# A trunk layer on eight cores: twelve merge-gate projection tiles moved from the projection into the scans

### What does this kernel compute?

```python
def mixer(u, lp, ssd_s0, ml_C0, ml_n0, ml_m0):
    proj = u @ lp['w_in']
    z, xbc, dt_raw, q, k, v, o, i_raw, f_raw, gates = _split(proj, IN_SPLITS)
    xbc = jax.nn.silu(dwconv1d(xbc, lp['ssd_conv_w'], lp['ssd_conv_b']))
    ...
    y_f, s_f = ssd_chunked(xs, dt[:, :, 0], A[0], Bm, Cm, ssd_s0[:, 0])
    y_b, s_b = ssd_chunked(_flip(xs), _flip(dt[:, :, 1]), A[1], _flip(Bm), _flip(Cm), ssd_s0[:, 1])
    ...
    y_ssd = y @ lp['w_o_ssd']
    ...
    y_ml = hm @ lp['w_o_ml']
    g_ssd, g_ml = _split(gates, (D_MODEL, D_MODEL))
    out = (jax.nn.sigmoid(g_ssd) * y_ssd + jax.nn.sigmoid(g_ml) * y_ml) @ lp['w_out']
```

### What was edited?

Twelve of the sixteen gate tiles (`MOVED`) are no longer made in the projection. The projection's input u, its high and low halves for the 274 columns, is stored to DRAM (`scr_mix`) and loaded again at the end of the first state part. The raw weights of a moved tile are loaded by GpSimd's queue into one of two buffers that lie in the old `raw` ring; ScalarE writes the high half (`mix_high`), VectorE the low half in place of the raw weights (`mix_low`), TensorE makes the 24 matmuls in four parts of six (`mix_part`), placed between the steps by the tables `FILL`, and ScalarE copies the sum out into `gate_of` in on-chip memory (`mix_out`), where the sigmoid is taken later. Tiles 0 to 3 are made in the state-space forward part, 4 and 5 in the mLSTM state part, 6 to 11 in the mLSTM forward part. The loads of the first `w_o` tiles wait for the last moved tiles, whose buffers they take. Masked C of the first two chunks (`masked_c`) is made in the state part instead of at the start of the forward part. `kc` now lies in `branch`, and `v_raw` and `c0` are opened only in the mLSTM state part, so their loads are issued there.

```diff
@@ -107,7 +107,9 @@
 
 TX, TK, TQ, TZ, TO, TG = 1, 13, 17, 21, 29, 37
 TC = TX + 10
-NT = 53
+MOVED = 12
+NT = 53 - MOVED
+KEPT = NT - TG
 
 
 SCAN_COLS = ((0, 0, W1), (1, O0, OUTER // 2), (2, O0 + OUTER // 2, OUTER // 2))
@@ -145,6 +147,7 @@
         "o": nc.dram_tensor("scr_o", [P, KD, M], F32).ap(),
         "gate": nc.dram_tensor("scr_gate", [2, P, KD, M], F32).ap(),
         "v": nc.dram_tensor("scr_v", [NA, P, D], F32).ap(),
+        "mix": nc.dram_tensor("scr_mix", [2, P, KD, M], F32).ap(),
         "rows": [nc.dram_tensor(f"scr_rows{c}", [48, SEL if c == 0 else C], F32).ap() for c in range(NC)],
     }
     with ExitStack() as ctx:
@@ -161,6 +164,7 @@
 
 
         branch = ctx.enter_context(nc.sbuf_tensor("branch", [P, 2, KD, M], F32))
+        raw_at = nc.sbuf_base
         raw = ctx.enter_context(nc.sbuf_tensor("raw", [P, RING, KD, P], F32))
         flat = branch[:, :, :, :].rearrange("p a b c -> p (a b c)")
         early = {"u": flat[:, 0:3 * ALL].rearrange("p (r t) -> p r t", r=3),
@@ -187,19 +191,26 @@
 
         ahead = {"raw": raw,
                  "gate": ctx.enter_context(nc.sbuf_tensor("gate_ml", [P, KD, M], F32)),
+                 "gate_s": ctx.enter_context(nc.sbuf_tensor("gate_ssd", [P, KD, M], F32)),
                  "raw_in": open_sems(nc, *[f"o_raw{i}" for i in range(O_RING)])}
         ahead["gate_in"], = open_sems(nc, "o_gate_ml")
         with ExitStack() as scan:
 
-            ml = {"kc": scan.enter_context(nc.sbuf_tensor("kc", [P, K_RING, 4, C], F32)),
+            mix = {n: scan.enter_context(nc.sbuf_tensor(f"mix_{n}", [P, KD, M], F32R)) for n in ("h", "l")}
+            mix["w"] = nc.alloc_sbuf_tensor_at("mix_w", [P, 2, 2, KD, P], F32R, offset=raw_at)
+            mix["raw"] = nc.alloc_sbuf_tensor_at("mix_raw", [P, 2, 2, KD, P], F32, offset=raw_at)
+            mix["gate"] = [ahead["gate"], ahead["gate_s"]]
+            mix["w_in"] = open_sems(nc, "mix_w_in0", "mix_w_in1")
+            mix["x_in"], mix["hi"], mix["lo"], mix["done"], mix["used"] = open_sems(
+                nc, "mix_x_in", "mix_hi", "mix_lo", "mix_done", "mix_used")
+            ml = {"kc": branch[:, 1, :, :].rearrange("p i t -> p (i t)")[:, 0:K_RING * 4 * C].rearrange(
+                      "p (r i t) -> p r i t", r=K_RING, i=4),
                   "v": scan.enter_context(nc.sbuf_tensor("v_one", [P, NC, MH, DV1], F32)),
-                  "vr": scan.enter_context(nc.sbuf_tensor("v_raw", [P, V_RING, MH, DV], F32)),
-                  "c0": scan.enter_context(nc.sbuf_tensor("c0", [P, 2, 4, DV1], F32)),
                   "kc_in": open_sems(nc, *[f"kc_in{i}" for i in range(K_RING)]),
                   "v_in": open_sems(nc, *[f"v_in{i}" for i in range(NC + V_RING)])}
             ml["c0_in"], = open_sems(nc, "c0_in")
-            ssd(nc, a, k, g, scr, o, branch, ml, early)
-            mlstm(nc, a, k, g, scr, o, branch, ml, ahead, early)
+            ssd(nc, a, k, g, scr, o, branch, ml, early, mix)
+            mlstm(nc, a, k, g, scr, o, branch, ml, ahead, early, mix)
         h = ctx.enter_context(nc.sbuf_tensor("h", [P, KD, M], F32))
         k["scl2"] = ctx.enter_context(nc.sbuf_tensor("scl2", [P, KD, 2], F32))
         rstd = ctx.enter_context(nc.sbuf_tensor("rstd_f", [P, M], F32))
@@ -614,6 +625,69 @@
             pool.wait_ge(lo_p, 1)
 
 
+def gate_of(mix, j):
+
+    n = KEPT + j
+    return mix["gate"][n // KD][:, n % KD, :]
+
+
+def mix_slot(mix, j):
+
+    return mix["w"][:, j % 2, :, :, :]
+
+
+def load_mix_tile(pool, a, mix, j):
+
+    if j >= 2:
+        pool.wait_ge(mix["done"], j - 1)
+    pool.dma_start(mix["raw"][:, j % 2, 1, :, :], a["w_in_ch"][NT + j]).then_inc(mix["w_in"][j % 2], 16)
+
+
+def mix_high(act, mix, j):
+
+    act.wait_ge(mix["w_in"][j % 2], 16 * (j // 2 + 1))
+    act.activation(mix_slot(mix, j)[:, 0, :, :], mix["raw"][:, j % 2, 1, :, :], ACT.Copy).then_inc(mix["hi"], 1)
+
+
+def mix_low(eng, mix, j):
+
+    eng.wait_ge(mix["hi"], j + 1)
+    eng.tensor_tensor(mix_slot(mix, j)[:, 1, :, :], mix["raw"][:, j % 2, 1, :, :],
+                      mix_slot(mix, j)[:, 0, :, :].bitcast(F32), ALU.subtract).then_inc(mix["lo"], 1)
+
+
+MIX_PARTS = 4
+
+
+def mix_part(pe, mix, acc, j, part):
+
+    if part == 0:
+        pe.wait_ge(mix["hi"], j + 1)
+        pe.wait_ge(mix["lo"], j + 1)
+        pe.wait_ge(mix["x_in"], 32)
+        if j >= 2:
+            pe.wait_ge(mix["used"], j - 1)
+    w = mix_slot(mix, j)
+    H = KD // MIX_PARTS
+    for kt in range(part * H, (part + 1) * H):
+        for n, (p, x) in enumerate(((0, mix["h"]), (0, mix["l"]), (1, mix["h"]))):
+            m = pe.matmul(acc[:, j % 2, 0:M], w[:, p, kt, :], x[:, kt, :], start=(kt == 0 and n == 0),
+                          stop=(kt == KD - 1 and n == 2), skip_group_check=True)
+    if part == MIX_PARTS - 1:
+        m.then_inc(mix["done"], 1)
+
+
+def mix_tile(pe, mix, acc, j):
+    for part in range(MIX_PARTS):
+        mix_part(pe, mix, acc, j, part)
+
+
+def mix_out(act, mix, acc, j):
+
+    act.wait_ge(mix["done"], j + 1)
+    act.activation(gate_of(mix, j), acc[:, j % 2, 0:M], ACT.Copy).then_inc(mix["used"], 1)
+
+
 def schedule():
 
 
...
@@ -1227,12 +1302,15 @@
                             pool.dma_start(decay_rows(scr, c)[:, d, :, :], x[d * SH:(d + 1) * SH, :]
                                            ).then_inc(early["rows_in"], 16)
                         pool.dma_start(scr["rows"][c][2 * SH:, :], x[ML, :]).then_inc(early["rows_in"], 16)
+            for n, x in enumerate((uh, ul)):
+                pool.dma_start(scr["mix"][n], x[:, :, S0:S0 + M].bitcast(F32)).then_inc(mix_stored, 16)
             for n, (b, c) in enumerate(VJOBS):
                 s, _ = out_slot(NT + n)
                 pool.wait_ge(ob_ready, V0 + n + 1)
                 pool.dma_start(scr["v"][c][:, b * V_WIDTH:(b + 1) * V_WIDTH], ob[:, s, 0:V_WIDTH]
                                ).then_inc(stored[s], 16)
             pool.wait_ge(early["rows_in"], 16 * ROW_DMAS)
+            pool.wait_ge(mix_stored, 32)
 
 
 def head_decay(g, d, c, gp):
...
@@ -1374,7 +1454,14 @@
                  ).then_inc(early["xc_in"][n % XC_RING], 16)
 
 
-def ssd_states(nc, a, k, g, scr, o, x, b, snap, sf, f, early):
+def masked_c(act, k, f, c):
+
+    for half in range(2):
+        act.activation(f["cm"][:, c % 2, half, :, :], f["bc"][:, c % 2, 2:4, :], ACT.Copy,
+                       scale=const(k, f"half{half}")).then_inc(f["cm_ready"], 1)
+
+
+def ssd_states(nc, a, k, g, scr, o, x, b, snap, sf, f, early, mix):
 
 
     with ExitStack() as ctx:
...
@@ -1493,6 +1580,10 @@
                     decays0_exp(act, f)
                 if n > SG:
                     decays_exp(act, g, f, n - 1)
+                if n == SG + 1:
+                    for c in range(2):
+                        act.wait_ge(f["bc_in"][c], 16)
+                        masked_c(act, k, f, c)
             decays_exp(act, g, f, S_EARLY - 1)
 
         @block.gpsimd
@@ -1517,6 +1608,12 @@
 
             for s in range(OUT_RING):
                 pool.wait_ge(early["stored"][s], 16 * len(range(s, NT - TX + V_BLOCKS * NA, OUT_RING)))
+            pool.wait_ge(tr_done, NA - 1)
+            for n, y in enumerate(("h", "l")):
+                pool.dma_start(mix[y][:, :, :], scr["mix"][n].bitcast(F32R)).then_inc(mix["x_in"], 16)
+            pool.wait_ge(tr_done, NA)
+            for j in range(2):
+                load_mix_tile(pool, a, mix, j)
 
         @block.vector
         def _(dve):
...
@@ -1640,9 +1738,8 @@
             for n in range(K_RING):
                 load_k(sp, scr, ml, n)
                 load_v_chunk(sp, scr, ml, n)
-            sp.dma_start(ml["c0"][:, :, :, :], a["s_ml"]).then_inc(ml["c0_in"], 16)
-            for n in range(NC, NC + V_RING):
-                load_v_chunk(sp, scr, ml, n)
+
+        MIX_LOADS, MIX_LOWS = {5: (2, 3)}, {1: 0, 3: 1, 7: 2, 9: 3}
 
         @block.gpsimd
         def _(pool):
@@ -1659,6 +1756,10 @@
                 if q in (1, 2) and 1 <= c < NC - 1:
                     pool.wait_ge(y_done, SG * c)
                     dt_x(pool, g, f, x, c + 1, q - 1)
+                for j in MIX_LOADS.get(u, ()):
+                    load_mix_tile(pool, a, mix, j)
+            load_mix_tile(pool, a, mix, 4)
+            load_mix_tile(pool, a, mix, 5)
 
         @block.tensor
         def _(pe):
@@ -1686,6 +1787,9 @@
                                   start=True, stop=True)
                 m.then_inc(sc_done, 1)
 
+            FILL = {2: ((0, 0),), 3: ((0, 1),), 4: ((0, 2),), 5: ((0, 3), (1, 0), (1, 1), (1, 2), (1, 3)),
+                    10: ((2, 0),), 11: ((2, 1),), 12: ((2, 2),), 13: ((2, 3),), 14: ((3, 0),), 15: ((3, 1),),
+                    16: ((3, 2), (3, 3))}
             scores(0)
             for u in range(STEPS):
                 c, r = u // SG, u % SG
@@ -1708,6 +1812,8 @@
                                                   s[:, gh * 256:gh * 256 + 256], start=True, stop=True,
                                                   skip_group_check=True)
```

(97 more changed lines are left out.)

31 lines of the change are left out of this document (18 added, 13 removed).

### Where does the old version spend its time?

One profiled execution on the slowest core, in us unless ns is written; L12 is line 12 of the kernel. 1 busy time (PEld: TensorE's weight loads), 2 busy tenths in 40 slices (PEclk: granted clock), 3 DMA queues, 4 the chain that ended last, 5 costly groups with the idle time before them and its releaser, 6 DMA issues. The chain is left out here.

```text
span 1043.2 us, 14633 instructions; the slowest of 8 cores (1031.7 to 1043.2 us)
## 1 busy us (share of the span) xinstructions
PE 900.5 (86%) x5612; PEld 789.3 (76%) x5612; DVE 555.1 (53%) x951; ACT 432.0 (41%) x847; POOL 163.7 (16%) x192
## 2 busy tenths in 40 slices
PE   4599999989989999999966677686498878999996
PEld 2278999968979999888844566566497867988884
DVE  2534367663232343101033674458658669999984
ACT  4353332222145545212028041644554465665652
POOL 0400000000001311110161202001345301111110
PEclk9799999989999999999988686878699989999997
DMA  8732554455364777414165183550354336666620
GB/s 266 251 121 89 164 166 140 143 198 172 134 219 136 206 215 225 145 50 117 51 185 170 54 220 103 177 188 1 107 201 144 121 142 201 205 204 217 205 81 24
DMA packets 65782, 160.63 MB, mean 154 GB/s; under 512 B 6512, under 2 KB 31264, under 8 KB 64816
## 3 DMA queue, kind: packets, MB, share of 16 engines
q1 hardware_dynamic: 59728, 138.73, 43.2%
q0 software_dynamic: 5984, 20.96, 5.1%
HBM read 139.32 MB, written 20.35 MB: 153 GB/s over the span
## 5 line engine op out<-in xcount | busy, mean ns | idle before, releaser
L1009 DVE TENSOR_TENSOR wl<-raw,wh 128x1024 fp32r<-128x1024 f32 x58 | 71.0, 1225 | 185.6 <-ACT wh L893 185.5
L277 PE MATMUL acc<-uh,wh 128*128 128x274 f32 (+3 forms) x616 | 165.0, 323 | 1.5 <-issue 1.5
L277 PE MATMUL acc<-uh,wl 128*128 128x274 f32 (+3 forms) x616 | 162.8, 319 | 0.0
L277 PE MATMUL acc<-ul,wh 128*128 128x274 f32 (+3 forms) x616 | 162.7, 319 | 0.0
L277 PEld LDWEIGHTS acc<-uh,wh 128*128 128x128 f32 x616 | 114.9, 191 | 16.1 <-issue 15.9
L277 PEld LDWEIGHTS acc<-ul,wh 128*128 128x128 f32 x616 | 115.9, 191 | 0.0
L277 PEld LDWEIGHTS acc<-uh,wl 128*128 128x128 f32 x616 | 115.6, 191 | 0.0
L893 ACT ACTIVATE wh<-raw 128x1024 fp32r<-128x1024 f32 x58 | 61.4, 1060 | 110.1 <-DMA raw<-in_w_in_ch 102.3
L2648 PE MATMUL acc_o<-a_hi,wh_o 128*128 128x274 f32 x192 | 59.2, 308 | 12.5 <-DVE a_lo L2691 8.2
L3045 DVE SCALAR_TENSOR_TENSOR y<-gp,par,y 128x128 f32<-128x128 f32 (+1 forms) x176 | 64.8, 368 | 7.1 <-ACT gp L2957 1.6
L2862 PE MATMUL uacc<-u,wh_u 128*128 128x274 f32 x176 | 52.5, 298 | 6.2 <-DVE u L3033 5.2
(11 more groups left out here) (412 smaller groups left out, 1901.1 us busy)
## 6 DMA issues: line engine op xcount, KB each, us to landing
raw<-in_w_in_ch SPq DMA_DIRECT2D x53, 512.0 KB, 5.3
raw_u<-in_w_up SPq DMA_DIRECT2D x44, 512.0 KB, 5.0
raw<-in_w_ada SPq DMA_DIRECT2D x38, 512.0 KB, 6.6
raw<-in_w_o SPq DMA_DIRECT2D x24, 512.0 KB, 4.4
raw_d<-in_w_down SPq DMA_DIRECT2D x22, 512.0 KB, 4.9
...
```

Of the source, the lines that this page charges most:

```text
L277: ins = pe.matmul(acc[:, bank, 0:n], w, act[:, kt, t0:t0 + n], start=(kt == 0 and s), stop=(last_k and e))
L1009: dve.tensor_tensor(lo, w, hi.bitcast(F32), ALU.subtract).then_inc(lo_done, 1)
```

### What were the times without the change?

| | |
|---|---|
| time, median of 3 runs | 1047.32 us (1044.38 to 1048.74) |
| the profiled execution: its time, and span of its slowest core | 1044.99 us, 1043.2 us |
| spans of the eight cores | 1031.7 to 1043.2 us |
| busy share: TensorE, its weight load, VectorE, ScalarE, GpSimd | 86%, 76%, 53%, 41%, 16% |
| mean granted TensorE clock of the slowest core | 0.921 |
| DMA | 160.63 MB, mean 154 GB/s |

### What happened to the run time?

Change in run time: -0.88%.

The kernel after took 1036.49 us (median of 4 runs, 1035.18 to 1039.22), beside 1045.97 us for the kernel before in the same series (4 runs): a ratio of 0.9912, 95% interval 0.9888 to 0.9937, or 9 to 10 us faster. The profiled execution's slowest core has a span of 1033.2 us.

What follows compares the result with a forecast made beforehand. TensorE was taken to bound the projection, while the scans had scattered TensorE idle time. The terms -36 + 17 + 5 + 6 - 4 - 8 = -20 us gave 1027 us, range 1006 to 1046 in 8 of 10 cases.

Steps and rivals of the forecast that it cites:

- The projection, -36 us: Projection, where TensorE sets the pace: twelve tiles at 3.0 us each leave, so 36 us go for certain.
- late buffers and loads, counted as nothing: Next weights, whose buffers the moved tiles hold, come later, but mostly behind first work; no time in the sum.
- 69 us of idle TensorE time: Four scan stretches: TensorE idles 13.2, 31.9, 5.6 and 18.1 us, 69 in all, in scattered waits.
- A good third of the tiles' matmuls on the path, +17 us: Scans: twelve tiles at about 3.8 us are 46 us of work; a good third, 17 us, lengthens the path.
- less 8 for a higher clock: Scans: a busier TensorE is granted more clock, so its 161 us of busy time shrink, 8 us on the path.
- VectorE's differences, +5 us: Scans: VectorE gets 12 differences of 1,225 ns, 14.7 us; often the one waited for, so 5 us count.
- The last tile in the serial end, +6 us: End of scans: last tile's difference follows a VectorE step, last transposes follow its matmuls; not hidden, 6 us added.
- The wait for `hs`: Late in the scans: a 9.7 us wait that hides tiles 9 and 10, but not the last tile.
- Masked C, -4 us: Start of the state-space scan: the 5.9 us wait for masked C gives back about 4 us.
- the way that the prediction named for a loss: Scans: half-rate clock in tiles (6.0 us each, 72 us), little in waits, late raw weights: 1056 us; slower 0.11.

### Why was the prediction right in direction and twice too large?

Forecast were 20 us less, 1027 us; measured were some 9 us, 1036.49 beside 1045.97 (ratio 0.9912). The main cause of the gain is the projection, 37.4 us shorter. The main cause of the shortfall is the mLSTM state part, which got 13.0 us longer, 33.0 to 46.0, by transfers more than by engine work: the stage moves 9.99 MB where it moved 6.97, and the runs put 6.5 us on loads that the change put off into it and 2.1 on the tiles' own bytes. The last two tiles, at the serial end of the scan, cost another 7.2 us there, where 6 were forecast for the last.

- **The projection, -36 us.** Twelve tiles at 3.0 us, counted from a stretch in which TensorE did 240 matmuls in 30.00 us. Measured -37.4. Right: a stage with one engine busy all the time, at full clock, gives back what is taken from it.

- **The step that failed: late buffers and loads, counted as nothing.** The prediction gave a word to the next weights that come later, "mostly behind first work", and left two other loads, `v_raw` and `c0`, out of the sum. (What it named did cost nothing at the start of the merge: its first split starts 2.6 us after the last gating step in both kernels.) The diff opens these two in the mLSTM state part, so that 2.1 MB of loads leave the forward part before it. The kernel before with only that moved took 39.5 us in this part, not 33.0, and 1057.38 us in all beside 1051.95: 6.5 of the 13.0 us. In the kernel after, with only the order of these loads changed (144 KB of decay rows first, `c0` last), the part took 42.9 us, not 46.0, so 3.1 us of the loss hang on which load goes first. The trace of before showed that there was no room: the part's DMA share was 0.71 as a mean, and in its middle 1.0 at over 300 GB/s:

```profile
647.40:655.40 8.00, 6.14 (x79) 5.08 (x80) 5.00 (x12) 6.45 (x15) 0.00 (x0) 1.00 1.02 355
655.40:663.40 8.00, 4.81 (x71) 3.98 (x69) 2.45 (x4) 7.10 (x18) 0.00 (x0) 1.00 1.11 315
```

  (windows of the kernel before; after the engines' busy times come the granted clock, the DMA share and GB/s). In the sum this part was pooled with the others as 69 us of idle TensorE time. Of its own 9.8 us of idle TensorE time (22.91 us busy in 32.7) 5.6 were waits for k, and VectorE waited for v (waits view of the kernel before, 639.4 to 672.1 us):

```profile
DVE vo L2103 <- DMA v_raw<-scr_v: 8.2, 2, 5.0
...
PE trk L2014 <- DMA kc<-scr_qk: 5.6, 5, 2.9
```

- **The tiles of that part.** With load, split and matmuls of tiles 4 to 6 cut to an eighth together, it took 40.8 us: 5.2 us are the tiles'. Their bytes alone gave 2.1, most matmuls alone 0.1, most of the splits alone nothing. That the rest stands in a row behind the transfers, load, split and matmuls one after another, is argued from this; no one engine's share would have told it. 6.5 and 5.2 leave 1.3 us that no run places. The raw weights go through GpSimd's queue and the rest through SyncE's, and still the one lengthens the other. The Trainium skill, page "DMA: Bandwidth & Descriptors", section "Issuing engines are not separate DMA queues", says that transfers from either run on the same 16 engines and interleave; the trace agrees: 0.78 MB less on GpSimd's queue, with SyncE's 9.04 MB as they were, shortened a part that waits for SyncE's transfers by 2.1 us.

- **A good third of the tiles' matmuls on the path, +17 us, less 8 for a higher clock.** Net 9 us were forecast. With 20 of 24 matmuls of every tile left out, the scans got only 3.1 us shorter (tail 2.5, mLSTM forward steps 1.4, mLSTM state part 0.1, state-space forward part 0.9 longer, which is within what such stages differ by). So the net was about a third of the forecast. The higher clock is there: with the tiles the granted clock is 0.83 in the state-space forward part and 0.87 in the mLSTM forward steps, without most of their matmuls 0.75 and 0.78, before 0.72 and 0.78. The scan's own matmuls are at the upper of the two levels (1.2 and 2.4 GHz) more of the time: their busy time in the scans is, as a mean of the eight cores, 109.4 us with the tiles, 119.5 without most of their matmuls and 117.9 before. Eight score matmuls took 2.05 us at a granted clock of 0.50 before and 1.13 at 1.00 after. How much of these 8 to 10 us of busy time lies on the path, and how much of the tiles' matmuls simply fell into waits, no run separates. The Trainium skill, page "TensorE: Matmul & The Clock Gate", section "What's actually happening", says that the hardware sets the clock by how busy the array has lately been; by that rule filled waits raise it, and the trace agrees.

- **VectorE's differences, +5 us.** Too small, or short of a term: the sum has none for ScalarE's high halves. With ScalarE's and VectorE's splits cut to an eighth together the scans lost 7.6 us (state-space forward part 3.5, mLSTM forward steps 1.5, tail 2.6), although VectorE's twelve differences are 14.7 us of work in 198. The state-space forward part is back at its old length without the splits (64.3 beside 64.6). So what the tiles cost there is the splits and not TensorE's work; which of the two engines it was is not shown. One difference of the twelve took 3.4 us instead of 1.2 on every core, while GpSimd multiplied.

- **The last tile in the serial end, +6 us.** Right in mechanism. The tail grew by 7.9 us, and with the last two tiles back in the projection it was 20.8 us, nearly as before (20.1). The gap between the last two gating steps went from 1.0 to 7.4 us, in which the last tile is split and multiplied. The wait for `hs` was not long enough for the tile before it, either: the prediction had it wholly hidden in 9.7 us, and the gating step behind the transposes came 3.8 us after `hs` instead of 1.2.

- **Masked C, -4 us.** Nothing came back: the state-space state part is at 46.9 us in both kernels. This part was not tested by itself. In the traces the wait on masked C is gone, but TensorE waits just as well for the part to end:

```profile
PE sc L1778 <- PEq L272: 4.4, 1, 4.4
```

  (waits of the kernel after at the end of that part; L272 is the barrier between the two parts). ScalarE makes its last decays until 530.6 us after and until 569.3 before, and the first scores are copied 3.2 and 3.9 us later. That ScalarE's earlier work sets the start, and masked C was only the last 0.7 us of it, is argued from this, not shown.

Of the way that the prediction named for a loss, a clock at half rate in the tiles and late raw weights, the clock did not come true: it rose. Loads were late, but mainly the part's own v and decay rows; for the tiles' raw weights ScalarE waited 11.4 us in the state-space forward part (6.8 at most at once), and no run shows that this cost time.
